# The third token group's convolution taps ahead of the first transposes' copies, and sixteen z units dealt out over four token groups

### What is the reference?

```python
z, xbc, dt_raw, g_lru, x_lru = jnp.split(u @ w_in, IN_SPLITS, axis=-1)
xbc = jax.nn.silu(causal_dwconv(xbc, conv_w, conv_b))        # 4 taps per channel, plus bias
xs, b_in, c_in = jnp.split(xbc, [1024, 1280], axis=-1)       # heads, B, C
...                                                          # chunked scan over 128 tokens
g = (y * jax.nn.silu(z)).reshape(bsz, seqlen, 2, 512)        # z gates the scan's output
y_ssd = rmsnorm(g, norm_w.reshape(2, -1))
```

### What was edited?

In VectorE's order of work, the taps of gi = 2 now come ahead of the copies of chunks 16 to 13, and the copies of chunks 12 to 9 come behind the taps of gi = 1, in both passes. In CONV of pass 1 a z unit follows four tiles of a token group and not all six, so that gi = 4, 3, 2 and 1 have four z units each, where they had six, six, four and none. TensorE's and ScalarE's order in pass 0 is as it was.

```diff
             for ct in CT_ORDER:
                 for g in range(2):
                     CONV[g].append(("cv", ct, gi))
-                if zleft:
+                if ct in (4, 5, 0, 2) and zleft:
                     CONV[1].append(("z", zleft.pop(0)))
...
                 conv_taps(g, 4)
                 conv_taps(g, 3)
+                conv_taps(g, 2)
                 for c in TRS[1]:
                     xb_copy(g, c)
-                conv_taps(g, 2)
-                for c in TRS[2]:
-                    xb_copy(g, c)
                 conv_taps(g, 1)
-                for c in TRS[3] + TRS[4]:
+                for c in TRS[2] + TRS[3] + TRS[4]:
                     xb_copy(g, c)
```

### What does the profiler show before the change?

One profiled execution on the slowest core, in us unless ns is written; L12 is line 12 of the kernel. 1 busy time (PEld: TensorE's weight loads), 2 busy tenths in 40 slices (PEclk: granted clock), 3 DMA queues, 4 the chain that ended last, 5 costly groups with the idle time before them and its releaser, 6 DMA issues.

```text
span 1149.1 us, 18310 instructions; the slowest of 8 cores (1140.1 to 1149.1 us)
## 1 busy us (share of the span) xinstructions
PE 1054.1 (92%) x5872; PEld 502.9 (44%) x5872; DVE 643.0 (56%) x864; ACT 509.1 (44%) x1065; POOL 257.2 (22%) x256
## 2 busy tenths in 40 slices
PE   2899778798888799999999999999999999999997
PEld 1454344444444354444445544444444444444443
DVE  3656568985689718998945553333333333334444
ACT  5425468974697638888434361111111111114443
POOL 6500058920587531432300000000000000000000
PEclk9999879999799879999999999999999999999999
DMA  9733522312455272111492029006200270001112
GB/s 208 171 68 44 90 56 93 110 39 26 79 109 104 56 185 36 19 19 37 152 217 44 1 44 140 1 1 86 52 1 1 39 127 1 1 1 55 74 74 92
DMA packets 46538, 79.08 MB, mean 69 GB/s; under 512 B 5984, under 2 KB 31840, under 8 KB 46448
## 3 DMA queue, kind: packets, MB, share of 16 engines
q0 software_dynamic: 29920, 28.87, 18.6%
q1 hardware_dynamic: 16528, 49.05, 14.0%
HBM read 98.27 MB, written 8.52 MB: 93 GB/s over the span
## 4 chain that ended last, share of the span: by engine, by line
PE 75%; DVE 7%; issue 6%; ACT 6%; DMA 4%; DVEq 0%; ACTq 0%; SPq 0%; POOLq 0%
PE P L1066 13%; PE P L1072 13%; PE P L1088 12%; PE P L978 5%; PE P L948 5%; PE P L970 5%; PE P L695 4%; PE P L781 3%; PE P L917 2%; DMA arena<-w_in 2%; ACT arena L1557 2%; PE P L926 2%; PE P L931 2%; PE P L688 2%; DVE arena L1195 2%
## 5 line engine op out<-in xcount | busy, mean ns | idle before, releaser
L1712 ACT ACTIVATE arena<-P 128x512 f32<-128x512 f32 x88 | 52.5, 597 | 340.8 <-PE P L1066 340.8
L1446 DVE TENSOR_TENSOR arena<-arena,P 128x512 bf16<-128x512 f32 x88 | 60.5, 688 | 238.4 <-PE P L1072 228.4
L1066 PE MATMUL P<-arena 128*128 128x512 bf16 x704 | 166.3, 379 | 0.5 <-DVE arena L1414 0.5
L1072 PE MATMUL P<-arena 128*128 128x512 bf16 x704 | 166.3, 379 | 0.0
L1088 PE MATMUL P<-arena 128*128 128x512 bf16 x704 | 157.8, 378 | 3.9 <-DVE arena L1454 2.9
L1454 DVE TENSOR_TENSOR arena<-arena,P 128x512 f32<-128x512 f32 x128 | 87.6, 687 | 56.3 <-PE P L1088 55.9
L1088 PEld LDWEIGHTS P<-arena 128*128 128x128 bf16 x704 | 64.7, 97 | 94.5 <-issue 28.8
L1072 PEld LDWEIGHTS P<-arena 128*128 128x128 bf16 x704 | 68.9, 98 | 83.1
L1066 PEld LDWEIGHTS P<-arena 128*128 128x128 bf16 x704 | 68.7, 98 | 83.0 <-issue 0.6
L1465 ACT ACTIVATE arena<-arena 128x1024 bf16<-128x1024 f32 (+1 forms) x49 | 51.8, 1056 | 89.4 <-DVE arena L1414 54.9
L1557 ACT ACTIVATE arena<-arena,ldc 128x128 f32<-128x128 f32 x256 | 79.2, 389 | 0.0
(11 more groups left out here) (177 smaller groups left out, 1596.2 us busy)
## 6 DMA issues: line engine op xcount, KB each, us to landing
arena<-x SPq DMA_DIRECT2D x32, 512.0 KB, 6.5
arena<-cs_rows SPq DMA_DIRECT2D x32, 512.0 KB, 4.2
out<-arena SPq DMA_DIRECT2D x16, 512.0 KB, 2.7
arena<-w_in POOLq DMA_DIRECT2D x12, 512.0 KB, 8.9
arena<-w_out SPq DMA_DIRECT2D x8, 512.0 KB, 6.3
arena<-w_in POOLq DMA_DIRECT2D x3, 1024.0 KB, 20.2
arena<-w_gate POOLq DMA_DIRECT2D x2, 1536.0 KB, 15.4
arena<-w_up POOLq DMA_DIRECT2D x2, 1536.0 KB, 25.3
```

The source lines that it names most:

```text
L1066: mm = pe.matmul(P[bg][:, :], lhsT=wgs[sl][:, kc, f * 128:(f + 1) * 128], rhs=u2T[:, kc, tg * 512:(tg + 1) * 512], start=kc == 0, stop=kc ...
L1072: mm = pe.matmul(P[bu][:, :], lhsT=wus[sl][:, kc, f * 128:(f + 1) * 128], rhs=u2T[:, kc, tg * 512:(tg + 1) * 512], start=kc == 0, stop=kc ...
L1446: dve.tensor_tensor(out=hb[:, f, :], in0=sgb[step % 2], in1=P[2 + step % 2][:, :], op=ALU.mult).then_inc(s_hf, 1)
```

### What were the times without the change?

| | |
|---|---|
| median of three runs | 1154.17 us (1151.5 to 1230.54) |
| the profiled execution's own time | 1150.99 us |
| its span on the slowest core | 1149.1 us (other cores from 1140.1 us) |
| TensorE busy | 1054.1 us, 92% of the span |
| VectorE busy | 643.0 us, 56% |
| ScalarE busy | 509.1 us, 44% |
| convolution stage, pass 0 | from about 120 to 154 us |
| convolution stage, pass 1 | from about 240 to 298 us |

### Faster or slower?

About level: a run takes 0.34% more time than it did.

| | before | changed |
|---|---|---|
| median of 17 runs each | 1153.07 us | 1157.41 us |
| ratio of the comparable runs | | 1.0034, 95% interval 1.0022 to 1.0047 |
| the profiled execution's own time | 1150.99 us | 1155.14 us |
| its span on the slowest core | 1149.1 us | 1153.3 us |

The ratio leaves out the executions in which the cores of one die showed a lower clock and the time was over 1170 us. So the change costs some 4 us, clear of the noise, and the median lies just above the top of the range that was forecast (1157 us). The page of the changed kernel has the strip of 40 slices; against the one of before, the clock is lower in slice 7, in the chunk loop of pass 0, and higher in slices 11 and 14.

A forecast was written before the change was run, and what follows sets the result against it. VectorE was taken to set the end of both stages. Pass 1's 2.2 us won, plus 1 from its clock, minus 1 in pass 0, made 2 us in 1154: likeliest 1152 us, within 1147 to 1157.

The forecast's parts named there:

- What bounds the stages: Both convolution stages: VectorE sets the end, idling 12.71 us in pass 0 and 10.79 us in pass 1 for first transposes.
- Pass 0's stage: Convolution stage of pass 0: TensorE waits 5.8 us, last taps end 3.5 us earlier, a loss of say 1 us.
- The third taps: Pass 0's stage: VectorE's third taps start near 122.6 us, when gi = 4's SiLUs free their buffers, and end near 131.4.
- loss of 0 to 2 us, say 1: End of pass 0's stage: transposes and gi = 1's convolution behind the last taps, 5 to 7 us to last SiLU, was 3.
- Pass 0's loop: Chunk loop of pass 0: the prediction's sum has no term for it.
- Pass 1: Convolution stage of pass 1: TensorE's 5.18 us wait goes, a new wait of some 3 us comes, 2.2 us won net.
- The extra microsecond from the clock in pass 1: Last 10 us of pass 1's stage: clock of 0.63 followed TensorE's idle time; keeping it busy wins 1 us more.
- The sum: Whole kernel: 2.2 + 1 - 1, 2 us won in 1154; within 2% given 0.94.
- The two weight loads: Behind pass 1's last z unit: start some 9 us later, land just before the chunk loop asks for them.
- The other side: Strongest way to slower: loads land late and pass 0 loses the full 2 us more, 1157 us; no separate chance given.

The follow-up runs named there:

- pass 1's part alone: Changed kernel with VectorE's old order put back in pass 0; pass 1 keeps new order and spread z units: 1.0010 of before (0.9991 to 1.0029).

### Why was the prediction wrong?

**The main cause.** In pass 0 VectorE now does the third token group's taps before it copies the first transposed chunks. TensorE, whose ring of two banks waits for those copies, stands still for 5.98 and then 3.62 us, and the convolutions behind each stop run at half clock, 12 of them in 4.31 us. The end of the stage now waits for these convolutions. This costs 1.4 us in the convolution stage, and the chunk loop behind it, untouched by the change, then runs at a mean clock of 0.81 instead of 0.90 over its first 40 us and takes 87.9 us where it took 85.4. With that order in pass 0 as the only edit the kernel measured 1.0035 times the kernel before (1.0016 to 1.0053), the whole loss (1.0034). With 44 idle-filling matmuls in the two stops, everything else as changed, stage and loop fell to 34.0 and 85.0 us, under their values before; the whole kernel then measured 1.0015 (0.9990 to 1.0041), too wide to show it alone. With TensorE kept busy in the same way in the kernel before, stage and loop were 34.0 and 85.5 us, so in pass 0 the order costs nothing but through the clock.

The loop's length goes with the clock and not with the order, across the seven kernels measured (before and changed, each also with the stops filled; the new order in pass 0 alone; pass 1's part alone; the z units spread alone): 83.9 to 84.1 us on cores at 0.96 over the first 40 us, 84.4 to 85.8 at 0.88 to 0.93, 87.1 to 88.5 at 0.78 to 0.83. An estimate from these 56 readings is 0.3 us of loop for each microsecond at half clock.

It stays open how the stops in the stage lengthen the half-clock spells of the loop. It is not by their length alone: the kernel before had stops of 5.14 and 3.85 us in this stage, and filling them took 0.4 us off its stage and nothing off its loop. Nor does one low spell simply last: on core 0 of the changed kernel the clock is full again from 148 to 150 us, between the second stop and the loop.

**What bounds the stages: half right.** The prediction said that VectorE sets the end of both stages. Before the change it did. With the change the last wait in pass 0 was ScalarE's 4.36 us for TensorE's convolution, which the prediction had seen coming, and in pass 1 VectorE itself waited 11.46 us for the last transposes.

**Pass 0's stage: right in size, but by luck.** The third taps were put at 122.6 to 131.4 us and ran from 123.3 to 132.2, in a stage that began 0.6 us later; TensorE's stop was put at 5.8 us and was 5.98; the last taps were put 3.5 us earlier and ended 3.6 us earlier. From there to the last SiLU the prediction put 5 to 7 us in place of 3. With taps 3.5 us earlier that makes anything from 1.5 us won to 0.5 lost, and not the "loss of 0 to 2 us, say 1" that it wrote. Measured, this stretch took 8.2 us, mean of eight cores (7.1 with the stops filled), and so the stage did lose 1.4 us.

**Pass 0's loop: the step that failed.** The sum ended with the stage and took the loop behind it as fixed, without a reason, though it did read a low clock as worth 1 us in pass 1. Measured, the loop lost 2.4 us, more than the stage. A sign of it stood in the trace of before: its loop already held spells at half clock, in a chain that hands each chunk from TensorE to VectorE, ScalarE and GpSimd and back.

**Pass 1: the gain was near in size, its account not.** Predicted were 5.18 us of TensorE's wait removed, some 3 us of new wait, 2.2 us net. Measured: 5.18 became 0.55, the new wait was 2.67, the stage 1.7 us shorter. But the prediction credited the filling of VectorE's idle time together with the z units. With the z units spread alone, VectorE's order as before, the stage was 4.7 us shorter and the kernel measured 0.9982 of before; the new order costs 3.0 us here too: the stop of 2.67 us, and the four convolution matmuls behind it take 1.91 us where they take 1.03 at full clock.

**The extra microsecond from the clock in pass 1: not won, and a loss behind it.** The step that the clock at the stage's end follows TensorE's long stop held: with that stop gone the clock of the last 10 us rose from 0.57 to 0.91, mean of eight cores. But the half-clock spell moved over the edge into the loop, whose first 10 us fell from 0.81 to 0.73, and this loop, which was taken as fixed too, grew by 1.3 us. All four kernels with spread z units have it at 101.8 to 102.3 us, with 11.8 to 14.0 us at half clock over its whole length; the three without have 100.2 to 100.6 us and 8.2 to 9.5. That is the same pattern as in pass 0, again some 0.3 us for each microsecond at half clock, but no run kept TensorE busy there, so for pass 1 the clock is only the likely cause.

**The sum, term by term.** Pass 1's stage was put at 2.2 us won and won 1.7; its clock at 1 won, where its loop lost 1.3; pass 0's stage at 1 lost and lost 1.4; pass 0's loop at nothing and lost 2.4. With 0.8 us in the rest of the kernel, which no run explains, this makes the 4 us.

**The two weight loads: right.** On core 0 they are issued 48.5 us into pass 1's stage where it was 38.5, so 10 us later (the prediction said 9), and 8.4 us ahead of the chunk loop. The trace shows no wait of TensorE for a load in that loop.

**The other side.** The prediction's strongest way to a slower kernel was late weight loads and the full 2 us in pass 0's stage, at 1157 us. The time came out there (1157.41 us), but the loads were in time, and pass 0's stage lost 1.4 us and not 2; what filled the gap was the two loops, 2.4 and 1.3 us, so the likeness of the number is luck.

The Trainium skill, page "TensorE: Matmul & The Clock Gate", section "HAM oscillation — how this bites in real kernels", tells that a wait between bursts of matmuls throttles TensorE and that the next burst starts cold. The trace agrees: after a stop of 5.98 us, 12 matmuls take 4.31 us, and with the stop filled 2.76 us.

### What carries over to other kernels?

A stop of TensorE can cost more than its own length, in the clock of what comes next, which can be a stretch that the edit never touches. How long the stops are does not tell the price: two stops of 5.98 and 3.62 us cost 1.7 us of the stage and 2.9 us of the loop, two of 5.14 and 3.85 us cost 0.4 us and nothing. So when an order is changed, look where TensorE's stops move to and who waits for the work behind them, and read the granted clock of the stretch that follows, on all cores, where engines wait for one another in turn, and not only of the stage that is edited. Filling another engine's idle time is worth nothing if the work put there delays a small ring that TensorE has to pass; here, bringing the transposes forward by moving z units was worth 4.7 us of a stage, and moving the taps ahead of their copies cost 3.0 us of it.

### What did the runs show of the hardware?

The half-clock spell at the end of pass 0's stage does not hang on the stops. In the changed kernel, core 0, the clock is full after both stops, from 148 to 150 us, and falls in the transposes that end the stage. Stretches of 2 us around the start of the loop:

```profile
148.00:150.00 2.00, 1.16 (x20) 1.00 (x21) 0.00 (x0) 1.94 (x8) 0.00 (x0) 1.00 0.00 0
...
152.00:154.00 2.00, 1.83 (x16) 1.34 (x15) 1.38 (x4) 0.00 (x0) 1.83 (x2) 0.50 0.00 0
154.00:156.00 2.00, 1.64 (x13) 0.93 (x11) 1.26 (x4) 1.66 (x3) 0.26 (x1) 0.50 0.00 0
...
162.00:164.00 2.00, 2.00 (x19) 1.16 (x18) 0.89 (x2) 2.00 (x7) 1.29 (x2) 0.50 0.61 238
164.00:166.00 2.00, 2.00 (x15) 1.04 (x13) 1.73 (x4) 0.87 (x3) 0.74 (x1) 0.95 0.01 4
```

From 152 to 156 us TensorE does nothing but transposes, is busy 1.83 and 1.64 of 2 us, and has half the clock; it is back at full only at about 164 us, 43 us after the stage's first matmul. With the two stops filled the clock of core 0 falls in the same transposes, but is back at about 158 us, 39 us after it:

```profile
144.00:146.00 2.00, 1.22 (x22) 1.09 (x22) 0.04 (x1) 1.80 (x8) 0.00 (x0) 1.00 0.00 0
...
148.00:150.00 2.00, 1.79 (x18) 1.48 (x16) 1.05 (x3) 0.06 (x1) 1.86 (x2) 0.50 0.00 0
...
158.00:160.00 2.00, 2.00 (x26) 1.17 (x25) 1.58 (x3) 2.00 (x8) 1.20 (x2) 1.00 0.35 123
```

And on core 1 of that same run it rose to full behind almost 6 us in which TensorE did only transposes:

```profile
153.00:154.00 1.00, 0.79 (x8) 0.54 (x7) 0.65 (x2) 0.76 (x1) 0.16 (x1) 0.50 0.00 0
...
155.00:156.00 1.00, 0.41 (x2) 0.19 (x2) 0.23 (x1) 0.81 (x3) 0.00 (x0) 1.00 0.00 0
```

The Trainium skill, same page, section "Part 4: PE-mode transpose", says that a transpose does not count as busy in the way a matmul does. The half clock of core 0 during its transposes agrees with that, the rise on core 1 does not, and no run here exchanged the transposes for matmuls.

The clock also differs between cores that run the same program side by side. With TensorE kept busy in the changed kernel, seven cores had 0.89 to 0.96 over the loop's first 40 us and one had 0.83; in the changed kernel itself all eight had 0.78 to 0.83. The order did not create the slow spells. It made the long ones the rule on every core.
